# Four loops of the experts' stage written out, on TensorE, ScalarE, VectorE and the queue of weights

## The edit

Each of the four loops becomes a Python loop, so that its body stands in the program once for each pass, with constants in place of the register that counted the passes. The bodies, their order and the branches on the flags stay as they are. TensorE's and the sync queue's bodies stand there 3 times instead of once, ScalarE's and VectorE's 18 times.

```diff
@@ the sync queue
-            with sp.Fori(0, BLOCKS // TURNS - 1) as g:
+            for g in range(BLOCKS // TURNS - 1):
                 for q in range(3, TURNS + 3):
                     load_turn(g, q, (0, 1))
                     load_turn(g, q - 1, (2,))
@@ TensorE
-            with pe.Fori(0, BLOCKS // TURNS - 1) as g:
+            for g in range(BLOCKS // TURNS - 1):
                 for q in range(2, TURNS + 2):
                     expert_turn(g, q)
@@ ScalarE
-            with act.Fori(1, BLOCKS // 2 - 1) as g:
+            for g in range(1, BLOCKS // 2 - 1):
                 for par in range(2):
                     expert_silu(g * 2 + (1 + par))
                     copy_act(g * 2 + par)
...
@@ VectorE
-            with dve.Fori(1, BLOCKS // 2 - 1) as g:
+            for g in range(1, BLOCKS // 2 - 1):
                 for par in range(2):
                     expert_act(g * 2 + (1 + par))
                     expert_rows(g * 2 + (2 + par), par)
...
```

## What the kernel has to compute

```python
N_GROUPS = 4
EXPERTS_PER_GROUP = 8
TOP_K = 2
D_EXPERT = D_MODEL // 2      # D_MODEL = 1024
MOE_BLOCK = 128

def routed_experts(ht, expert_idx, combine_w, w_gate, w_up, w_down):
    ...
    xs = x_pad[src_tok].reshape(n_blocks, MOE_BLOCK, d)
    ...
    def expert_block(args):
        xb, e = args
        g = xb @ w_gate[e]
        u = xb @ w_up[e]
        return (jax.nn.silu(g) * u) @ w_down[e]

    ys = lax.map(expert_block, (xs, block_expert)).reshape(n_rows, d)
    contrib = (ys[dest].astype(jnp.float32) * w_sorted[:, None]).astype(ht.dtype)
    return jnp.zeros((t, d), ht.dtype).at[tok_sorted].add(contrib)
```

## Where the time went without the edit

| | |
|---|---|
| time, median of 3 runs | 2566.75 us (2566.26 to 2568.59) |
| the profiled execution | 2567.39 us, span 2565.6 us |
| TensorE busy | 2334.9 us (91%) |
| VectorE busy | 1170.9 us (46%) |
| ScalarE busy | 868.6 us (34%) |
| moved by DMA | 414.44 MB, of it 201 MB of experts' weights (96 transfers of 2 MB) |

### Profiler output for the unedited kernel

One profiled execution on the slowest core, in us unless ns is written; L12 is line 12 of the kernel. 1 busy time (PEld: TensorE's weight loads), 2 busy tenths in 40 slices (PEclk: granted clock), 3 DMA queues, 4 the chain that ended last, 5 costly groups with the idle time before them and its releaser, 6 DMA issues.

```text
span 2565.6 us, 33712 instructions
## 1 busy us (share of the span) xinstructions
PE 2334.9 (91%) x11928; PEld 1615.7 (63%) x11929; DVE 1170.9 (46%) x2261; ACT 868.6 (34%) x1607; POOL 81.5 (3%) x84
## 2 busy tenths in 40 slices
PE   5999999999998998889999999879989789888786
PEld 3777567888886775668888867747855433333332
DVE  4435755534535346755435443774442432323234
ACT  3223743322323225723313243563333121212122
POOL 0000000000000000000000000000000111111110
PEclk7998799999999996999999999999999899999998
DMA  8662044323333741033233212203404599999996
GB/s 265 181 188 92 2 132 132 99 91 99 99 84 88 208 140 34 2 99 99 91 99 99 104 54 82 83 17 99 132 33 199 213 387 376 408 412 397 410 395 241
DMA packets 251786, 414.44 MB, mean 162 GB/s; under 512 B 21447, under 2 KB 226897, under 8 KB 239185
## 3 DMA queue, kind: packets, MB, share of 16 engines
q1 hardware_dynamic: 235649, 398.25, 44.3%
q0 software_dynamic: 11520, 8.43, 1.0%
q10 hardware_dynamic: 4432, 5.24, 0.6%
HBM read 420.24 MB, written 25.17 MB: 174 GB/s over the span
## 4 chain that ended last, share of the span: by engine, by line
PE 76%; DVE 7%; DMA 7%; issue 5%; ACT 3%; SPq 1%; ACTq 0%; PEld 0%; DVEq 0%; PEldq 0%
PE bank L722 9%; PE bank L724 9%; PE bank L723 9%; PE bank L650 6%; PE bank L652 6%; PE bank L651 6%; DMA arena<-in_expert_up_w 6%; PE bank L1100 4%; PE bank L1109 3%; PE bank L1101 3%; PE bank L769 2%; PE bank L743 2%; PE bank L759 2%; PE bank L630 2%; PE bank L601 1%
## 5 line engine op out<-in xcount | busy, mean ns | idle before, releaser
L650 PE MATMUL bank<-hT_r,arena_r 128*128 128x512 f32 x704 | 295.4, 420 | 35.4 <-DVE arena_r L1664 20.0
L1100 PE MATMUL bank<-arena,xT 128*64 128x512 f32 x560 | 264.8, 630 | 49.2 <-DMA arena<-in_expert_up_w 31.6
L652 PE MATMUL bank<-hT_r,arena_r 128*128 128x512 f32 x704 | 277.6, 394 | 0.0
L724 PE MATMUL bank<-hT_r,arena_r 128*128 128x512 f32 x704 | 275.4, 391 | 0.0
L1101 PE MATMUL bank<-arena,xT 128*64 128x512 f32 x560 | 265.2, 630 | 0.0
L651 PE MATMUL bank<-arena_r 128*128 128x512 f32 x656 | 258.6, 394 | 0.0
L723 PE MATMUL bank<-arena_r,S_r 128*128 128x512 f32 x528 | 206.9, 392 | 0.0
L2221 DVE TENSOR_TENSOR hT<-hT,bank 64x512 f32<-64x512 f32 x80 | 54.8, 686 | 329.9 <-ACT hT L1606 266.5
L650 PEld LDWEIGHTS bank<-hT_r,arena_r 128*128 128x128 f32 x704 | 134.1, 191 | 77.7 <-ACT hT_r L1235 20.8
L1100 PEld LDWEIGHTS bank<-arena,xT 128*64 128x64 f32 x560 | 79.4, 145 | 160.2 <-issue 155.9
L1109 PE MATMUL bank<-arena,hT 128*64 128x512 f32 x560 | 132.6, 619 | 23.4 <-ACT hT L1610 18.4
(11 more groups left out here) (431 smaller groups left out, 4424.1 us busy)
## 6 DMA issues: line engine op xcount, KB each, us to landing
arena<-in_expert_gate_w SPq DMA_DIRECT2D x32, 2048.0 KB, 14.4
arena<-in_expert_up_w SPq DMA_DIRECT2D x32, 2048.0 KB
arena<-in_expert_down_w SPq DMA_DIRECT2D x32, 2048.0 KB, 19.7
arena<-in_w_up SPq DMA_DIRECT2D x88, 512.0 KB, 4.9
arena<-in_w_in SPq DMA_DIRECT2D x68, 512.0 KB, 6.3
arena<-in_w_down SPq DMA_DIRECT2D x40, 512.0 KB, 4.1
arena<-in_w_mod SPq DMA_DIRECT2D x16, 1024.0 KB, 10.2
S<-in_w_mod SPq DMA_DIRECT2D x32, 512.0 KB, 4.7
```

The lines of the kernel that those rows point to most:

```text
L650: mm(b[:, :], w_h, hT_r[:, k, :], start=start, stop=False)
L652: return mm(b[:, :], w_l, hT_r[:, k, :], start=False, stop=stop)
L724: return mm(b[:, :], w_slot(arena_r, i, piece)[:, at:at + P], hi, start=False, stop=stop)
L1100: mm(bank[half][gate0:gate0 + SUB, :], x, expert_weights(slot, 0)[:, k, :], start=k == 0, stop=k == KD - 1)
```

## Measured

New time over old: 0.9983, so close to no change.

| | kernel before | with the four loops written out |
|---|---|---|
| time, median of 19 runs each | 2566.91 us (2564.09 to 2571.68) | 2563.52 us (2560.57 to 2566.72) |
| ratio | | 0.9983 (95% interval 0.9977 to 0.999) |
| the profiled execution | 2567.39 us, span 2565.6 us | 2560.74 us, span 2558.9 us |

The change takes 3.4 us off, 0.13% by the medians and 0.17% by the ratio. The profiled execution of after is one of the fastest of its 19, so the two profiles differ by more (6.7 us) than the medians do.

A forecast was written before the change was run, and what follows sets the result against it. The prediction took the weight stream to bound the experts' stage; 1 to 2 us from ScalarE and VectorE and 2 us from TensorE were summed to 3 us off 2566.75, forecasting 2564 us, range 2556 to 2571.

The forecast's parts named there:

- The stage is bound by weights, and only its earlier part can gain: Experts' stage: the weight stream bounds it; only in the earlier part, some 200 us, can a faster sequencer start transfers sooner.
- ScalarE's and VectorE's returns: Steps back to their loops' heads: some 0.1 us a block over 16 or so early blocks, 1 to 2 us saved.
- TensorE's returns: TensorE's loop: at most 4.3 us in two waits at line 1100, half of it taken as the loop, 2 us saved.
- two unexplained waits: TensorE's waits at line 1100 for no visible reason, 4.3 us together, the longest 2.7 us.
- The third return that was counted: TensorE's loop was taken to return three times, all three within the at most 4.3 us at line 1100.
- The step that failed: Earlier part: TensorE nearly full, 37.25 of 40 us; its loop returns costed from waits at line 1100, 2 us.
- The code to be fetched, as the way to the other side: ScalarE's and VectorE's code fetched through full DMA; four or five fetches holding TensorE 2.7 us each: 2578 us; slower, chance 0.14.

## Afterwards

### Why the prediction was right, and where it was not

The main cause of the gain is TensorE's loop. With that loop alone written out the kernel took 0.9985 of the time of before (95% interval 0.9971 to 0.9999), and with it cut into three loops of one pass, the other loops untouched, 0.9984 (0.9974 to 0.9995), against 0.9983 for the whole change. With the other three loops alone written out it took 0.999 (0.9978 to 1.0001), so the times by themselves don't rule out a share of theirs; the profiles put it at 1 us or less in the early part. The forecast of 2564 us, within 0.2%, met the measured 2563.52 us. Its sum did not: it left out the largest term of the early part, and what the late part takes back. That these left the total so near to the forecast is in part luck.

- *The stage is bound by weights, and only its earlier part can gain.* This held. Counted between ScalarE's copies of the turned activations, line 1610, the way from block 0 to block 15 became 8.0 us shorter in a second profile of the change, while that from block 15 to block 38, where transfers rule, went from 291.17 to 293.23 us and took 2.1 us back (1.4 us if counted to the last block, 39). Why it took back as much isn't settled.
- *ScalarE's and VectorE's returns, 1 to 2 us.* At its lower end, or a little below. With no return of TensorE and no half clock in the early part, the way to block 15 took 187.20 us with the other three loops in place and 186.42 and 186.22 us with them written out: 0.8 and 1.0 us, of which the sync queue's share wasn't told apart, and of which 0.2 to 0.3 us lie in one step that waits for weights. Their branches back take 40 to 56 ns.
- *TensorE's returns, 2 us, as half of two unexplained waits of 4.3 us.* Right in size: the step over the first return went from 14.42 to 12.59 us, 1.8 us. It is one of the two waits as a whole, 1.54 us, and the other, 2.7 us, stayed. The second return cost at most 0.4 us, beside a wait for weights. The third return that was counted is none, since the last pass falls through.
- *The step that failed: TensorE in the earlier part was costed by sequencer time alone.* Ahead of the gate products of blocks 5, 8 and 15, each behind an empty spare block, TensorE waits for rows; behind such a gap the granted clock can fall to half, and then the gate and up products take 1.06 us instead of 0.59 us. The profile of before had this three times, with a granted clock of 0.50 behind 2.30 to 2.52 us of idle; the 0.96 in its stretches of 40 us was the trace of it. One such stretch costs 1.7 us: at the same idle of 2.01 us ahead of block 8, the step took 18.59 us at half clock, with TensorE's loop alone written out, and 16.89 us at full clock, with it cut into three loops of one pass.
- *What set the gap.* TensorE's waits against a register's value put register work between the arrival of the rows and the products. With the loop, 0.33, 0.33 and 0.54 us lay between the two; with TensorE's loop alone written out, 0.04 us, and the idle was 0.28 to 0.50 us shorter (0.34 to 0.57 us with all four). Putting that work ahead of the last wait, loops kept, helped two places of three by 0.28 and 0.15 us and left the time at 0.9997. Putting a load of 0.31 us into the gap, loops gone, brought the idle to 2.66 us and the time to 0.9993.
- *The gap alone doesn't decide the clock.* In the three profiles in which TensorE's loop leads back it fell at 7 of 9 such places. In the four in which it doesn't, and with the flag loaded early, it fell at 2 of 12. In the kernel before it fell behind 2.30 us of idle and held behind 2.44 us, ahead of block 18. What else decides isn't settled. By these counts the change is worth (7/9 - 2/12) x 3 x 1.7 = 3.1 us of clock in an average execution, an estimate from few cases. With 1.8 us for the return, about 1.3 us for shorter gaps (0.38, 0.34 and 0.57 us) and 2.1 us taken back it makes 4.1 us, near the 3.4 us measured.
- *The code to be fetched, as the way to the other side.* The packets came, and no wait shows that they cost. In the stage the written-out code of ScalarE, VectorE and the sync queue appears on the instruction queue q14, which the prediction did not look at: 5 packets (0.04 MB) in the kernels with these three loops, 10 to 12 (0.08 to 0.10 MB) in those without. TensorE's wait of 2.7 us, by which the prediction priced a fetch, stayed a single one. The queue q8 moved fewer packets without TensorE's way back. With TensorE's loop alone written out, and then with all but it:

```profile
q8 instruction: 36, 0.59, 0.4%
```

```profile
q8 instruction: 40, 0.66, 0.4%
```

The three kernels in which TensorE's loop leads back show 40, the others 36 or 37, so there are about two packets more for each of the two returns. The Trainium skill, "Advanced Engine Details and Errata", section "ISA Cache", says that instructions are cached in lines of 16 KB, or 256 instructions; the trace agrees in size, 0.66 MB in 40 packets being 16.5 KB each. That the return waits for these packets fits the count and the 3.4 and 6.0 us that it takes, but is argued and not shown.

### What to carry to other kernels

A loop's way back is read at its own line for each engine: here 40 to 56 ns on the sync queue, ScalarE and VectorE, and 3.4 to 6.0 us for TensorE's body of ten blocks, hidden wherever products or transfers run beside it. What a loop's register puts between a wait and the work behind it isn't read there, but in the gaps: 0.33 to 0.54 us here. Before such a loop is written out, ask where its return sticks out and whether the stage is bound elsewhere; writing out TensorE's loop alone would have done nearly all of this change by the ratios measured (0.9985 against 0.9983), though their intervals are too wide to tell such shares apart. A few tenths of a microsecond of sequencer work in a gap between products can cost several times as much through the clock (a load of 0.31 us, and behind it half clock at two places of three, at 1.7 us each), so a granted clock a little under 1.00 in a nearly full stretch deserves a look at the places behind its gaps.

### What the runs showed of the hardware that was not expected

- A branch back took 3.4 and 6.0 us on TensorE, while the same branch took 76 ns where it led nowhere and 40 to 56 ns on the other engines. The Trainium skill, "Advanced Engine Details and Errata", section "Control Flow Timing", gives about 108 ns for a compare-and-branch. The loop branches of the other engines, and TensorE's where it doesn't go back, are below that here. TensorE's branches on the flags of empty spare blocks, 202 to 347 ns in the changed kernel, are above it, TensorE's returns are far above it, and the measurement decides.
- The same gap of 2.01 to 2.02 us was followed by full clock at three places and by half clock at two, in two kernels whose TensorE programs differ only in the loop's own instructions.
- Written-out code was fetched with no cost that shows: 7 packets more came on q14, and TensorE's unexplained wait at line 1100 in the earlier part is 2.7 us once, ahead of the loop, as before.
